# Modulation weights loaded uncast and weighed on VectorE; Hyena's filter made beside the feed-forward

## The chip, the cores and the metric

One Trainium2 chip, all 8 cores, each running the same program on its own part of the batch. The metric is the device time in microseconds of the slowest core. Engines are TensorE (PE; its weight loads are PEld), VectorE (DVE), ScalarE (ACT), GpSimd (POOL) and SyncE (SP), which issues DMAs. A matmul writes to one of eight PSUM banks of 512 fp32 columns.

## The reference, cut to what matters

Two layers on 1024 tokens of width 1024 per core. Layer 0 mixes with a gated convolution and an RG-LRU, then a SwiGLU of width 2816. Layer 1 mixes with latent attention and Hyena's long convolution, then a top-2 SwiGLU of 8 experts.

```python
def adaln(cond, w_mod, b_mod):
    m = jax.nn.silu(cond) @ w_mod + b_mod      # (1024,) @ (1024, 6144)
    return jnp.split(m, 6, axis=-1)            # shift, scale, gate, twice

def hyena_filter(L, w1, b1, w2, b2, w3):
    ...
    hid = jnp.sin(z @ w1.astype(F32) + b1.astype(F32))
    hid = jnp.sin(hid @ w2.astype(F32) + b2.astype(F32))
    hf = hid @ w3.astype(F32)
    ...
    h_fwd = hf[:, :HY_W] * decay
    h_bwd = hf[:, HY_W:] * decay
    k = jnp.concatenate([h_fwd, jnp.zeros((1, HY_W), F32), jnp.flip(h_bwd[1:], axis=0)], axis=0)
    return k / jnp.sum(jnp.abs(k), axis=0, keepdims=True)
```

The six parts of `m` of a layer scale and shift the input of each norm (columns 0 to 15 and 24 to 39 of `mod`, as 48 columns of 128 rows) and weigh what is added to `x` (16 to 23 and 40 to 47). The filter depends on no token: it needs small inputs of its own alone.

## The kernel before

Everything is written by hand: one program for each engine, with semaphores between them (`wait_ge(*at(name, key))` waits for the instruction that carries `sig(name, key)`). An engine goes through its program in order, so what stands behind a wait waits too.

**Stages.** Norm 0 and layer 0's modulation; the convolution (projections on PE, four parts `j`, 70 to 134 us); the RG-LRU (eight parts, to 310); the output projection (to 374); norm 1; the feed-forward in two units `un`, each of 11 steps `jj` (four blocks of 8 matmuls: gate and up for two halves of the tokens; ACT's `Silu` at L1012 and DVE's product at L1337 empty the banks) and 16 blocks of 11 matmuls down (L560), whose banks DVE adds to `x` (L1342), to 645; norm 2; the latents (`p1`, to 742); Hyena's short convolution (`p2`, L1513) with the transposes of `zf` (L697), to 846; the filter (`p3a`, L706 to L721 on PE, L1160 to L1170 on ACT, L1531 to L1569 on DVE), to 945; Hyena's Fourier matmuls (`p3`, L736 and L752), to 1030; values (L766), attention, output projection 1, router and experts.

**Weights.** Cast weights go through a ring of six slots of 8 KB a partition (`ring0` to `ring5`). The list `LOADS` fixes their order, and so the slot of each; load `i` waits until the user of load `i - 6` has signalled (`rfree`). POOL issues them as casts from fp32 to bf16, at L1799. The Fourier tables `Fk`, `Fz` and `iF` are bf16 already and are issued by SP (L1981) into the same ring. POOL also issues `casts(a, b)` (L1818): 36 half matrices of the experts, cast from HBM to HBM, needed by the experts alone. 0 to 4 stand in the RG-LRU, 5 to 7 among the feed-forward's loads, 8 to 21 from its end to the short convolution, 22 to 35 before the attention.

**Modulation.** 24 of the ring's loads are `w_mod`, 12 for each layer, each of 1024 rows and 512 columns (`modw`, `("wm0", g)`, `("wm1", g)`). `adaln` on PE (L481) multiplies 32 blocks of 128 x 128 of each with one bf16 column of `siluc`, into bank 2, 0, 4, 5 or 7, and `modulation` on DVE (L1298 to L1308) adds the bias and makes `gs`. `adaln` stands in five places of PE's program: before the convolution (groups 0 to 3), before the output projection (4 to 9), after the sums of norm 1 (10, 11 and layer 1's 0 to 5), and before the transposes of `zf` (6 to 11).

**The filter.** SP waits for the end of `p2` (all of `zf` transposed and copied), then issues the filter's inputs (L2025), two pairs of tables, and `decay` in eight pieces (L2031), two ahead. PE, ACT and DVE make two small layers with a sine each, 16 products of 64 x 128 with 64 x 512 in fp32 in banks 0 to 5, DVE multiplies them with `decay` into `ymix` (L1556), ACT and DVE take absolute values, and PE sums those (L721) in bank 7 for `rS`.

**Banks.** Block `u` of the feed-forward uses bank `u % 8` and waits for the reader of block `u - 8` (`free_ffn`); so does the output projection.

Of the kernel before, what the change touches and what calls it, by code (L numbers as in the profile page):

```python
# [15 lines left out]
T = 1024  # L16
# [15 lines left out]
for _sem, _events in {  # L32
# [4 lines left out]
    "act_hyena": "Kt zbi", "act_attn": "vt qnk pT dbs", "act_router": "lg hev xev g5e exg", "act_moe": "sgm tev ysq yln yrs", "dve_mod": "mod gs0 gs prm ones",  # L37
# [57 lines left out]
for _g in range(4):  # L95
    LOADS.append(("wm0", _g))
# [3 lines left out]
for _g in range(4, 10):  # L100
    LOADS.append(("wm0", _g))
for _g in range(4):
    LOADS.append(("wo0", _g))
LOADS += [("wm0", 10), ("wm0", 11)]
for _g in range(6):
    LOADS.append(("wm1", _g))
# [8 lines left out]
for _g in range(6, 12):  # L115
    LOADS.append(("wm1", _g))
# [8 lines left out]
FBLK = ((0, 512), (512, 512), (1024, 384))  # L125

# [36 lines left out]
def program(table):  # L163
# [90 lines left out]
    siluc = m.put("siluc", [128, 8], BF16)  # L254
# [29 lines left out]
    ix1 = m.put("ix1", [128, 10], I32)  # L284
    x = m.put("x", [128, 8, T])
# [31 lines left out]
    hd = [m.put(f"hd{i}", [128, T]) for i in range(3)]  # L317

    m.cur = base
    actt0 = [m.put(f"actt{i}", [128, T], BF16) for i in range(11)]  # L320
    sgt0 = [m.put(f"sgt{i}", [128, 512]) for i in range(3)]

# [23 lines left out]
    rS = m.put("rS", [128, 4])  # L346
    base2 = m.cur
    zin = m.put("zin", [33, T])
    fw1 = m.put("fw1", [33, 64])
    fw2 = m.put("fw2", [64, 64])  # L350
    fw3 = m.put("fw3", [64, 1024])
    fb1 = m.put("fb1", [64, 1])
    fb2 = m.put("fb2", [64, 1])
    hid = [m.put(f"hid{i}", [64, T]) for i in range(2)]
    ta = m.put("sin_a", [64, T])
    tb = m.put("sin_b", [64, T])
    ti = m.put("sin_i", [64, T], I32)
    dec = [m.put(f"dec{i}", [128, 512]) for i in range(2)]
    fws = m.put("fws", [64, 1024])
    hz = m.put("hz", [1, 512])  # L360
    hfab = [[m.put(f"hfab{i}_{q}", [128, 512], BF16) for q in range(2)] for i in range(2)]
    hab = [m.put(f"hab{i}", [128, 512], BF16) for i in range(8)]
    m.cur = base2
# [106 lines left out]
    def pe_program():  # L470
        mm, tr = pe.h.matmul, pe.h.transpose

        def adaln(L, g0, g1, bank):

            for g in range(g0, g1):
                pe.wait_ge(*at(rsem(("wm%d" % L, g)), ("wm%d" % L, g)))
                v = rtile(("wm%d" % L, g), 8, 512)
                for oc in range(4):
                    col = g * 4 + oc
                    for kc in range(8):  # L480
                        i = mm(PS[bank][:, col:col + 1], v[:, kc, oc * 128:(oc + 1) * 128], siluc[:, kc:kc + 1],  # L481
                               start=(kc == 0), stop=(kc == 7))
                i.then_inc(*sig("modmm", (L, g), ("rfree", ("wm%d" % L, g))))
# [20 lines left out]
        def out_proj(L):  # L504

            for g in range(4):
                n = ("wo%d" % L, g)
                v = rtile(n, 12, 256)
                for o2 in range(2):
                    oc = g * 2 + o2  # L510
                    for hh in range(2):
                        u = oc * 2 + hh
                        if u >= 8:
                            pe.wait_ge(*at("xup", ("op", L, (u - 8) // 2, (u - 8) % 2)))
                        pe.wait_ge(*at(rsem(n), n))
                        for kc in range(12):
# [4 lines left out]
                            i = mm(PS[u % 8][:], v[:, kc, o2 * 128:(o2 + 1) * 128], ym[kc][:, HS[hh]],  # L521
# [13 lines left out]

        def ffn_unit(un):
            u = un * 60
            jj = 0
            for b, (c0, w) in enumerate(FBLK):
                pair = (("fg", un, b), ("fu", un, b))  # L540
                vs = [rtile(p, 8, w) for p in pair]
                for jc in range(w // 128):
                    for k in range(4):
                        free_ffn(u - 8)
                        pe.wait_ge(*at(rsem(pair[k // 2]), pair[k // 2]))
                        proj(PS[u % 8], k % 2, vs[k // 2], jc * 128, 1).then_inc(
                            *sig("fgu", (un, jj, k), ("rfree", pair[k // 2])))
                        u += 1
                    jj += 1
            for g in range(4):  # L550
                nm = ("fd", un, g)
                v = rtile(nm, 11, 256)
                for o2 in range(2):
                    oc = g * 2 + o2
                    for hh in range(2):
                        free_ffn(u - 8)
# [132 lines left out]
        for tc in range(8):  # L689
            if tc == 7:  # L690
                pe.wait_ge(*at("mod", (1, 24)))
# [1577 lines left out]
```

## Time and profile before

| | us |
|---|---|
| median of 3 runs | 1899.07 (1896.27 to 1899.96) |
| profiled execution, its time | 1906.91 |
| its span on the slowest core, core 4 | 1905.9 |
| spans of the eight cores | 1865.6 to 1905.9 |
| mean granted TensorE clock of core 4 | 0.857 |
| busy: PE, DVE, ACT, POOL | 1381.4, 617.6, 637.9, 265.7 |

The profile is of one execution on core 4. "Busy" of an engine is time inside instructions; the DMA share is the mean busy share of the core's 16 DMA engines, which the packets' overlap can carry over 1. q0 is the queue of casts and other DMAs that POOL issues, q1 that of SP. The clock is the granted share of 2.4 GHz. An "x16" behind a matmul counts entries of the trace; one fp32 matmul makes two.

### The profile page before, as it was taken

To read this page: it belongs to the slowest core of one execution; us is meant where nothing else is said; L and a number is where in the kernel's file an instruction comes from. 1 tells how busy PE (TensorE), PEld (TensorE's weight loads), DVE (VectorE), ACT (ScalarE), POOL (GpSimd) and SP (SyncE) were. 2 spreads that over 40 slices of the span, in tenths; PEclk is the share of its full clock that TensorE was granted. 3 is DMA by queue.
4 is the path that set the end of the run, shared out by engine and by line. 5 is a ranking of instruction groups with operands and counts; after the bars stand their busy time and mean duration, and the time that the engine had idled before them with its cause. 6 is when DMAs were issued, how large, how long until landed. Compare 5 with 4: busy or idle time off the path is not lost.

```text
span 1905.9 us, 18976 instructions; the slowest of 8 cores (1865.6 to 1905.9 us)
## 1 busy us (share of the span) xinstructions
PE 1381.4 (72%) x6804; PEld 631.0 (33%) x6921; DVE 617.6 (32%) x780; ACT 637.9 (33%) x861; POOL 265.7 (14%) x287
## 2 busy tenths in 40 slices
PE   2669881859999866423597899979363989989980
PEld 0223331324444222121243344434031444444440
DVE  0435993221222312502353155442120211112216
ACT  2306882141011434421220555540461222222212
POOL 1022333010000101100003000001013111111103
PEclk9879995969999878755598899999586999999995
DMA  9969958999986899999345999929906175987418
GB/s 182 131 87 134 109 63 107 147 135 129 122 94 64 93 130 130 116 158 133 102 133 76 115 110 108 114 37 152 154 2 170 50 272 176 341 288 279 185 56 264
DMA packets 147916, 259.60 MB, mean 136 GB/s; under 512 B 20867, under 2 KB 100867, under 8 KB 145008
## 3 DMA queue, kind: packets, MB, share of 16 engines
q0 software_dynamic: 121200, 206.87, 68.5%
q1 hardware_dynamic: 26624, 51.51, 9.8%
q8 instruction: 58, 0.95, 0.2%
q14 instruction: 34, 0.28, 0.1%
HBM read 491.35 MB, written 79.72 MB: 300 GB/s over the span
## 4 chain that ended last, share of the span: by engine, by line
PE 56%; DMA 16%; issue 11%; DVE 6%; ACT 6%; SPq 4%; POOL 2%; DVEq 0%; ACTq 0%; POOLq 0%
PE ps L501 13%; PE ps L930 10%; PE ps L521 5%; PE ps L942 4%; PE ps L560 4%; DMA wt<-exw_up,ix 4%; SPq L1981 3%; PE ps L736 3%; PE ps L602 3%; DMA ring<-l_w_mod 2%; PE ps L817 2%; PE ps L815 2%; PE ps L828 2%; PE ps L830 2%; DMA ring<-l_w_in 2%
## 5 line engine op out<-in xcount | busy, mean ns | idle before, releaser
L501 PE MATMUL ps<-h,ring 128*128 128x512 bf16 (+1 forms) x1422 | 343.6, 399 | 69.2 <-DVE ymix L1386 18.5
L930 PE MATMUL ps<-wt,hT 128*128 128x512 bf16 (+1 forms) x1081 | 234.1, 368 | 16.1 <-DMA wt<-exw_up,ix 13.5
L501 PEld LDWEIGHTS ps<-h,ring 128*128 128x128 bf16 (+1 forms) x1456 | 146.9, 102 | 266.8 <-issue 116.9
L930 PEld LDWEIGHTS ps<-wt,hT 128*128 128x128 bf16 x1104 | 107.2, 99 | 122.2 <-issue 24.1
L1752 DVE TENSOR_TENSOR aexp<-sgm,ps 128x512 bf16<-128x512 f32 (+1 forms) x69 | 44.4, 644 | 284.4 <-PE ps L930 223.9
L1215 ACT ACTIVATE pT<-ps 128x1024 bf16<-128x1024 f32 x96 | 98.2, 1024 | 83.5 <-PE ps L817 83.5
L942 PE MATMUL ps<-wt,aT 128*128 128x512 bf16 x490 | 110.8, 379 | 1.7 <-ACT aT L1246 0.8
L977 ACT ACTIVATE sq<-x 128x512 bf16<-128x512 f32 x64 | 34.7, 616 | 219.2 <-PE ps L489 85.8
L1263 ACT ACTIVATE sgm<-ps 128x512 f32<-128x512 f32 (+1 forms) x69 | 38.8, 562 | 196.7 <-PE ps L930 189.4
L521 PE MATMUL ps<-ymix,ring 128*128 128x512 bf16 x376 | 86.2, 390 | 15.3 <-DVE ymix L1622 9.4
L481 PE MATMUL ps<-siluc,ring 128*128 128x1 bf16 x768 | 22.1, 165 | 101.9 <-DMA ring<-l_w_mod 79.5
L489 PE MATMUL ps<-sq,ones_bf 128*128 128x512 bf16 x62 | 30.1, 538 | 73.5 <-ACT sq L977 41.3
L1012 ACT ACTIVATE sgt<-ps 128x512 f32<-128x512 f32 x44 | 26.2, 597 | 159.7 <-PE ps L501 159.7
L560 PE MATMUL ps<-actt,ring 128*128 128x512 bf16 x345 | 75.9, 379 | 0.4
L817 PE MATMUL ps<-qr,kr_all 128*128 128x512 bf16 x192 | 74.2, 387 | 2.3 <-ACT kn L1199 1.2
L815 PE MATMUL ps<-qn,kn 128*128 128x512 bf16 x185 | 71.3, 385 | 2.9 <-DVE at L1610 1.4
L1337 DVE TENSOR_TENSOR actt<-sgt,ps 128x512 bf16<-128x512 f32 x44 | 30.3, 688 | 131.4 <-PE ps L501 131.4
L942 PEld LDWEIGHTS ps<-wt,aT 128*128 128x128 bf16 x506 | 49.5, 98 | 58.1 <-issue 1.0
L1317 DVE TENSOR_TENSOR nt<-x,rstd 128x512 f32<-128x512 f32 x64 | 43.1, 691 | 75.1 <-ACT rstd L982 49.1
L602 PE MATMUL ps<-U,dg 128*128 128x512 f32 x128 | 60.3, 625 | 4.5 <-ACT av L1057 2.9
L828 PE MATMUL ps<-pT,v 128*128 128x512 bf16 x187 | 56.4, 381 | 6.8 <-DVE obs L1618 4.5
L521 PEld LDWEIGHTS ps<-ymix,ring 128*128 128x128 bf16 x384 | 38.4, 100 | 62.7 <-issue 20.1
(276 smaller groups left out, 1861.7 us busy)
## 6 DMA issues: line engine op xcount, KB each, us to landing
ring<-l_w_mod POOLq DMA_DIRECT2D x24, 1024.0 KB, 32.2
exw_gate<-l_exp_gate POOLq DMA_DIRECT2D x12, 1408.0 KB, 67.7
exw_up<-l_exp_up POOLq DMA_DIRECT2D x12, 1408.0 KB, 89.0
yrows<-ysb SPq DMA_DIRECT2D x23, 512.0 KB, 3.0
ring<-l_w_in POOLq DMA_DIRECT2D x11, 1024.0 KB, 13.5
exw_down<-l_exp_down POOLq DMA_DIRECT2D x6, 1536.0 KB, 82.3
exw_down<-l_exp_down POOLq DMA_DIRECT2D x6, 1280.0 KB, 65.0
ring<-l_w_out POOLq DMA_DIRECT2D x8, 768.0 KB, 25.1
```

What stands on the lines that cost most here:

```text
L501: i = mm(out[0:M, :], v[:, kc, col:col + M], H(kc, hh), start=(kc == 0), stop=(kc == 7))
L521: i = mm(PS[u % 8][:], v[:, kc, o2 * 128:(o2 + 1) * 128], ym[kc][:, HS[hh]], start=(kc == 0), stop=(kc == 11))
L560: i = mm(PS[u % 8][:], v[:, kc, o2 * 128:(o2 + 1) * 128], actt0[kc][:, HS[hh]], start=(kc == 0), stop=(kc == 10))
L602: i = mm(PS[7 * j % 4 * 2 + hh], dg[j % 2][:, k, :], U4[:, k + hh * 512:k + (hh + 1) * 512], start=(k == 0), stop=(k == 3))
L736: i = mm(PS[(f % 2) * 4 + 2 * w + part][:], fv[:, c, col:col + 128], SD(part, c) if w == 0 else ZTM(c), start=(c == 0), stop=(c == 7))
L815: mm(PS[2 * pair + hh], kn[hd_ % 2][:, kt * 128:(kt + 1) * 128], qn[hd_ % 2][:, HS[hh]], start=True, stop=False)
L817: i = mm(PS[2 * pair + hh], kr_all[:, kt * 128:(kt + 1) * 128], qr[hd_ % 2][:, HS[hh]], start=False, stop=True)
L828: mm(PS[4 + hh], vt[kt][:, hd_ * 128:(hd_ + 1) * 128], p_[:, HS[hh]], start=(kt == 0), stop=(kt == NKT - 1))
L930: i = mm(PS[v % 2 * 2 + k][:, 0:w], hT[s % 2][:, kc * 128:(kc + 1) * 128], ex(s, (EXG, EXU)[k] + (kc * 1408 + c0) * 2, w), start=(kc == 0) ...
L942: i = mm(PS[6 + hh], aT[s % 2][:, kc * 128:(kc + 1) * 128], ex(s, EXD + (kc * 1024 + hh * 512) * 2, 512), start=(kc == 0), stop=(kc == 10))
L1215: av_(out=pT[k % 4][:], in_=P2[(kt + max(0, min(4, (kt - 1) // 2))) % 2], func=AF.Exp, scale=SC).then_inc(*sig("pT", (hd_, kt)))
L1981: d(out=rtile(name, k, n), in_=src).then_inc(*sig(rsem(name), name, by=16))
```

## The change

Modulation: `w_mod` leaves the ring. SP loads it uncast, 48 loads of 256 rows by 1024 columns (1 MB), into three fp32 buffers `wsb`; DVE weighs each with two instructions (`weigh`: rows times their own element of `siluc`, summed into one of two accumulators `wac` of 128 x 1024), and after four loads PE sums the partitions of each of 8 column blocks with a column of ones (`mod_sums`), 12 groups. Filter: its buffers move into the feed-forward's stage, its matmuls to banks 6 and 7 beside the feed-forward's blocks, which keep banks 0 to 4; bank 5 and 7 take the sums. Output projections use seven banks. The casts leave the feed-forward: 5 to 11 stand behind it. `x` is waited for piece by piece.

```diff
-for _g in range(4):
-    LOADS.append(("wm0", _g))
...
+MODBANK = (2, 2, 7, 7, 7, 5, 5, 5, 5, 5, 5, 5)
+MODCOL = (0, 8, 16, 24, 32, 48, 0, 8, 16, 24, 32, 40)
...
+        def mod_sums(g):
+
+            pe.wait_ge(*at("wgh", (g, 7)))
+            for c in range(8):
+                col = MODCOL[g] + c
+                i = mm(PS[MODBANK[g]][:, col:col + 1], wac[g % 2][:, c * 128:(c + 1) * 128], one1[:], start=True, stop=True)
+            i.then_inc(*sig("modmm", g))
...
+                if n == 1 and hh == 1:
+                    mod_sums(4)
...
-                        if u >= 8:
-                            pe.wait_ge(*at("xup", ("op", L, (u - 8) // 2, (u - 8) % 2)))
+                        if u >= 7:
+                            pe.wait_ge(*at("xup", ("op", L, (u - 7) // 2, (u - 7) % 2)))
+                        if L == 0 and u == 12:
+                            mod_sums(3)
...
+        def filter_step(un, jj):
+
+            if un == 0 and jj in (1, 6):
...
+                for hh in range(2):
+                    mm(PS[6 + hh][0:64, :], (fw1, fw2)[li][0:(33, 64)[li], :], (zin, hid[0])[li][0:(33, 64)[li], HS[hh]],
+                       start=True, stop=True).then_inc(*sig("mlp", (li, hh)))
+            elif un and jj < 8:
+                pe.wait_ge(*at("hid", 1))
+                pe.wait_ge(*at("w3", 1))
+                for k in (2 * jj, 2 * jj + 1):
+                    if k >= 2:
+                        pe.wait_ge(*at("hft", k - 2))
+                    mm(PS[6 + k % 2][:], hid[1][:, jj * 128:(jj + 1) * 128], fws[:, k % 2 * 512:(k % 2 + 1) * 512],
+                       start=True, stop=True).then_inc(*sig("hf", k))
+            elif un and jj == 10:
+                pe.wait_ge(*at("hft", 15))
...
-                        free_ffn(u - 8)
+                        free_ffn(u - 5)
...
+                    filter_step(un, jj)
+                    if jj in ((5, 9), (3, 7, 10))[un]:
+                        mod_sums((5 + (jj - 5) // 4, 8 + (jj - 3) // 3)[un])
...
+                if g == 2:
+                    mod_sums((7, 11)[un])
...
-        pe.wait_ge(*at("silu", 0))
-        adaln(0, 0, 4, 2)
+        mod_sums(0)
+        mod_sums(1)
...
-        adaln(0, 4, 10, 0)
-        pe.wait_ge(*at("mod", (0, 16)))
+        mod_sums(2)
...
-        adaln(0, 10, 12, 4)
-        adaln(1, 0, 6, 5)
...
-        adaln(1, 6, 12, 7)
...
+        def weigh(n):
+
+            g, q = divmod(n, 4)
+            a_, w = wac[g % 2], wsb[n % 3]
+            dve.wait_ge(*at("ws%d" % (n % 3), n))
+            for i in range(2):
+                kc = 2 * q + i
+                if kc == 0:
+                    if g >= 2:
+                        dve.wait_ge(*at("modmm", g - 2))
+                    ts(out=a_[:], in0=w[:, 0, :], scalar1=siluc[:, 0:1], scalar2=None, op0=ALU.mult).then_inc(
+                        *sig("wgh", (g, 0)))
+                else:
+                    dve.wait_ge(*at("wgh", (g, kc - 1)))
+                    stt(out=a_[:], in0=w[:, i, :], scalar=siluc[:, kc:kc + 1], op0=ALU.mult, in1=a_[:],
+                        op1=ALU.add).then_inc(*sig("wgh", (g, kc)))
...
+                if L == 0:
+                    weigh(12 + oc)
...
+                weigh(20 + 14 * un + jj)
+                filter_step(un, jj)
+                if un == 0 and jj == 6:
+                    modulation(0, 40, 48, 5)
...
+                if oc < 3:
+                    weigh(31 + 14 * un + oc)
...
+        for n in range(8):
+            weigh(n)
...
+            weigh(8 + j)
...
-            casts(5 + 2 * un, 7 + un)
...
-        casts(8, 13)
-        modw(1, 6, 8)
+        casts(5, 12)
...
-        casts(13, 17)
-        modw(1, 8, 12)
+        casts(12, 17)
...
+        def mod_weights(n0, n1):
+
+            for n in range(n0, n1):
+                g, q = divmod(n, 4)
+                if n >= 3:
+                    sp.wait_ge(*at("wgh", ((n - 3) // 4, (n - 3) % 4 * 2 + 1)))
+                d(out=wsb[n % 3][:], in_=wview(W["l%d_w_mod" % (g // 6)], q * 256, 2, g % 6 * 1024, 1024)).then_inc(
+                    *sig("ws%d" % (n % 3), n, by=16))
+
         for c in range(8):
-            d(out=x[:, c, :], in_=xv[:, c, :]).then_inc(*sig("xin", c, ("xin", "all"), by=16))
+            d(out=x[:, c, :], in_=xv[:, c, :]).then_inc(*sig("xin%d" % c, 0, by=16))
+            if c in (1, 3, 5):
+                mod_weights(c // 2, c // 2 + 1)
...
+        mod_weights(3, 12)
         sp.wait_ge(*at("u4z", 0))
...
+        fence(sp, "inB", ("pe", "act", "dve", "pool"))
+        mod_weights(12, 20)
+        sp.wait_ge(*at("op", (0, 7, 1)))
...
+            if c == 2:
+                mod_weights(20, 36)
+            if c >= 2:
+                mod_weights(34 + c, 35 + c)
+                sp.wait_ge(*at("hft", 2 * (c - 2) + 1))
+            d(out=dec[c % 2][:], in_=dv[:, c, :]).then_inc(*sig("dec%d" % (c % 2), c, by=16))
+        mod_weights(42, 48)
...
         tables(0, 1)
-        fence(sp, "p2", ("pe", "act", "dve"))
...
+        tables(1, 4)
```

On ACT the filter's steps stand behind the `Silu`s of steps 1, 5, 6 and 10 of unit 0 and 1 to 8 of unit 1. On DVE they stand behind `weigh` in steps 2 to 4 and 7 to 9 of unit 0 (two of the sine's six instructions each) and 0 to 9 of unit 1. `mod_weights(3, 12)` stands on SP behind the 19 constants of L2000; the filter's six inputs and the first two pieces of `decay` are issued behind the output projection. `rS` is taken, and all of layer 1's modulation made, after unit 1.

## Rows read from the trace of the kernel before

**Rows 1.** The chain that ended last, in order of time: start us, us, what

```profile
39.03 31.34 DMA ring<-l_w_in
...
139.01 7.11 PE ps L602 x16
...
311.06 18.64 DMA ring<-l_w_out
...
343.07 10.74 PE ps L521 x49
...
389.81 29.74 DMA ring<-l_ffn_up
...
793.94 45.03 DMA ring<-l_w_mod
...
862.13 28.83 SPq L1981
...
910.52 10.59 DMA dec<-decay
924.02 17.42 PE ps L716 x20
```

**Rows 2.** Stretches: us, busy PE, PEld, DVE, ACT, POOL; PEclk, DMA share, GB/s

```profile
260.00:310.00 50.00, 22.19 (x184) 10.66 (x183) 41.07 (x42) 31.10 (x29) 12.92 (x11) 0.70 0.30 40
310.00:374.00 64.00, 45.28 (x252) 21.17 (x256) 13.23 (x20) 1.89 (x3) 9.49 (x11) 0.81 1.17 152
...
413.00:645.00 232.00, 228.51 (x1034) 103.44 (x1054) 54.15 (x76) 27.48 (x45) 20.59 (x23) 0.99 0.86 103
...
671.00:742.00 71.00, 43.18 (x165) 17.75 (x168) 10.31 (x16) 27.00 (x47) 3.19 (x4) 0.77 1.04 140
742.00:846.00 104.00, 44.19 (x354) 23.50 (x353) 40.30 (x55) 43.37 (x56) 12.10 (x15) 0.72 1.03 131
846.00:945.00 99.00, 36.48 (x72) 12.97 (x74) 26.87 (x42) 16.05 (x24) 0.00 (x0) 0.52 0.78 128
945.00:1031.00 86.00, 84.16 (x376) 37.88 (x384) 41.22 (x64) 13.70 (x20) 2.12 (x3) 0.98 0.41 92
```

**Rows 3.** DMA queues, 26 to 70 us

```profile
q0 software_dynamic: 6051, 6.10, 98.8%
```

**Rows 4.** DMA queues, 1070 to 1190 us

```profile
DMA packets 5139, 13.07 MB, mean 109 GB/s; under 512 B 142, under 2 KB 142, under 8 KB 5131
```

**Rows 5.** DMA queues, 1 to 26 us

```profile
q1 hardware_dynamic: 1725, 4.22, 56.2%
q0 software_dynamic: 1228, 1.24, 37.9%
```

**Rows 6.** DMA queues, 850 to 920 us

```profile
q1 hardware_dynamic: 4850, 5.12, 28.5%
```

**Rows 7.** Timeline of SP's issues, 20 to 80 us: start us, us

```profile
29.94 2.53 SPq L2000 DMA_DIRECT2D n<-l_norm  x2
```

**Rows 8.** Groups by line: out<-in, count; busy us, mean ns; idle before, releaser

```profile
L602 PEld LDWEIGHTS ps<-U,dg 128*128 128x128 f32 x128 | 24.8, 199 | 37.3 <-issue 37.3
...
L481 PEld LDWEIGHTS ps<-siluc,ring 128*128 128x128 bf16 x768 | 21.4, 102 | 103.9 <-issue 103.7
...
L1376 DVE SCALAR_TENSOR_TENSOR cv<-U,conva,cv 128x1024 f32<-128x1024 f32 x8 | 10.3, 1284 | 6.1 <-ACT cv L1034 5.7
```

**Rows 9.** Timeline of ACT, DVE and PE: start us, us, instruction, count, idle before

```profile
54.42 11.40 ACT L995 ACTIVATE h<-nt,mod,gs 128x512 bf16<-128x512 f32 x16 [15.29 <-DVE nt L1317]
...
387.21 11.38 ACT L995 ACTIVATE h<-nt,mod,gs 128x512 bf16<-128x512 f32 x16
...
816.73 1.23 DVE L1524 TENSOR_TENSOR zf<-cvh,zf 128x1024 f32<-128x1024 f32 x1
...
1041.52 11.91 PE L766 MATMUL ps<-ring,ckva 128*128 128x512 bf16 x47 [11.64 <-DMA ring<-l_wv]
```

**Rows 10.** The page's DMA share, tenths in 40 slices of 47.6 us

```profile
DMA  9969958999986899999345999929906175987418
```

More of the change, by code:

```diff
@@ L321, in program @@
     sgt0 = [m.put(f"sgt{i}", [128, 512]) for i in range(3)]
+    fw1 = m.put("fw1", [33, 64])
+    fw2 = m.put("fw2", [64, 64])
+    fb1 = m.put("fb1", [64, 1])
+    fb2 = m.put("fb2", [64, 1])
+    fws = m.put("fws", [64, 1024])
+    hid = [m.put(f"hid{i}", [64, T]) for i in range(2)]
+    dec = [m.put(f"dec{i}", [128, 512]) for i in range(2)]
+    hz = m.put("hz", [1, 512])
+    hfab = [[m.put(f"hfab{i}_{q}", [128, 512], BF16) for q in range(2)] for i in range(2)]
+    wsb = [m.put(f"wsb{i}", [128, 2, 1024]) for i in range(3)]
+    assert m.cur <= 229344 - 8192
+    m.cur = 229344 - 8192
+    wac = [m.put(f"wac{i}", [128, 1024]) for i in (1, 0)][::-1]
+    m.cur = base - 12 * 2048
+    zin = m.put("zin", [33, T])
+    ta = m.put("sin_a", [64, T])
+    tb = m.put("sin_b", [64, T])
+    ti = m.put("sin_i", [64, T], I32)
+    assert m.cur == base - 4 * 2048
+    fw3 = m.put("fw3", [64, 1024])
+    hab = [ym[8 + i // 2][:, i % 2 * 512:(i % 2 + 1) * 512] for i in range(8)]
     m.cur = base
@@ new lines, in filter_taps @@
+        def filter_taps(c):
+            dve.wait_ge(*at("dec%d" % (c % 2), c))
+            for part in range(2):
+                k = 2 * c + part
+                dve.wait_ge(*at("hf", k))
+                tt_(out=SD(part, c), in0=PS[6 + part][:], in1=dec[c % 2][:], op=ALU.mult).then_inc(
+                    *(sig("hft", k) if c else sig("hfz", k)))
+            if c == 0:
+                ts(out=hz[:], in0=PS[6][0:1, :], scalar1=0.5, scalar2=None, op0=ALU.mult).then_inc(*sig("hfz", 2))
+                dve.wait_ge(*at("hfz", 2))
+                for q in range(2):
+                    stt(out=SD(q, 0)[0:1, :], in0=PS[7][0:1, :], scalar=0.5, op0=ALU.mult, in1=hz[:],
+                        op1=ALU.add).then_inc(*sig("hft", q))
@@ new lines, in filter_absmax, with filter_step @@
+        def filter_absmax(c):
+            dve.wait_ge(*at("hfab", (c, 1)))
+            tt_(out=hab[c], in0=hfab[c % 2][0][:], in1=hfab[c % 2][1][:], op=ALU.max).then_inc(*sig("hab", c))
+        def filter_step(un, jj):
+            if un == 0 and jj == 2:
+                dve.wait_ge(*at("fcst", "all"))
+                for part in range(2):
+                    tt_(out=fws[:, part * 512:(part + 1) * 512], in0=fw3[:, 0:512], in1=fw3[:, 512:1024],
+                        op=(ALU.add, ALU.subtract)[part]).then_inc(*sig("w3", part))
+            if un == 0 and jj in (2, 3, 4):
+                filter_sin(0, 2 * jj - 4, 2 * jj - 2)
+            elif un == 0 and jj in (7, 8, 9):
+                filter_sin(1, 2 * jj - 14, 2 * jj - 12)
+            elif un:
+                if jj < 8:
+                    filter_taps(jj)
+                if 2 <= jj <= 9:
+                    filter_absmax(jj - 2)
```

238 lines of the change are left out of this document (81 added, 157 removed).

## The prediction

> **What bounds the kernel now.** I read the stages first, then the chain, then the DMA queues. The chain [rows 1] has four kinds of waiting that the change touches. The first projection waits 31 us for its input weights. The output projection waits 18.6 us for its own, the feed-forward 29.7 us for `ffn_up`, which stands behind eight modulation loads on POOL's queue, and the transposes of layer 1 wait 45 us for the last modulation weights. Then comes Hyena's filter, from 846 to 945 us, where the chain holds SP stuck in its own issues (28.8 us in the longest), 10.6 us of `decay` and 17.4 us of filter matmuls. The stages [rows 2] show the other side. TensorE is busy 228.5 of 232 us in the feed-forward at clock 0.99, so what is put there is paid for. It is busy 36.5 of 99 us in the filter at clock 0.52, so what leaves there comes back in full. And the DMA share is 0.86 or more in the stages from 310 to 846 us; what is idle is the filter's tail, Hyena (0.41) and a seventh of the feed-forward. Before 310 us only 260 to 310 us idles, and nothing is moved into it. The question is thus not how much waiting leaves the chain (125 us of DMA waits and 99 us of filter) but how much of it the 16 DMA engines allow.
>
> **Prices of the DMA.** A cast into SBUF moves 6.10 MB at 98.8% of 44 us, 140 GB/s of what is written [rows 3], so a modulation load (1.05 MB written, 2.1 read) costs 7.5 us, and 24 of them 180 us. Experts' casts from HBM to HBM run at 109 GB/s [rows 4]: 1.44 MB each, 13.2 us. The uncast load is nearest to `x`, also fp32 in 4 KB rows: SP's queue moved 4.22 MB in 56.2% of 25 us, 300 GB/s [rows 5]. So one of the 48 new loads (1.05 MB) costs 3.5 us and all of them 168 us. The change saves hardly any DMA time (12 us); it moves it. Fourier tables have 1 KB rows: 5.12 MB in 28.5% of 70 us, 257 GB/s [rows 6], 4.1 us each.
>
> **Start.** Weights 0 to 2 ride between the pieces of `x`, but 3 to 7 are issued on SP behind 19 constants, whose last is issued at 32.5 us [rows 7]. Five loads of 3.5 us with three buffers, two weighings of 2 x 1.28 us [rows 8] on the way, 16 weight loads of fp32 at half clock (3.4 us) and the small sums put the modulation at about 63 us. Now `h` begins at 54.4 us [rows 9]. The input weights land earlier, since four casts (30 us) no longer stand before them, but `h` becomes the last arrival: **+9 us**, between -5 (the saturated total, 12.6 MB at 300 and 3.1 at 140 GB/s, is 64 us against the 70.4 at which the chain's wait ends) and +20. Weights 8 to 11 are weighed at the end of each part of the convolution, after `ymix` is signalled and while TensorE does the next part's projections (32 matmuls at 0.22 us, 7 us or more): nothing. If they come late, that cover is gone and the next `U` is late by as much.
>
> **Output projection.** No modulation load stands ahead of it on POOL now. The queue was idle before, so 0.79 MB takes 5.6 us and some latency: 9 instead of 18.6 us, **-10** (0 to -12). VectorE gets two passes of 1.28 us after each pair of updates, 2.6 beside 5.3 us of matmuls (24 of the 49 in a 10.74 us piece [rows 1]), and TensorE has seven banks of lead: nothing while the weights are there.
>
> **Entry of the feed-forward.** Its first weights go out behind the output projection's. Then `h`, from 387 us and 11.4 us long [rows 9], is what it waits for: two blocks follow it and full speed is reached at about 399, where it was at 419.7. **-21**, 0 at worst.
>
> **Inside it.** Twenty fp32 matmuls of 512 columns, each two passes in the trace; 16 such take 7.11 us at full clock [rows 1], 40 take 17.8. The 32 sums of `hab` cost 0.8 us. Seven groups of modulation sums have 8 fp32 weight loads of two passes: bounds are 16 x 28 ns, the spacing of the bf16 ones (21.4 us over 768), and 16 x 194 ns (24.8 over 128), the busy time of an fp32 load [rows 8], 0.45 to 3.1 us. I take the middle, 1.7, as these loads have nothing under which to hide: 12 us. Together **+30** (21 to 40); the other five groups add 1 or 2 in gaps. The Trainium skill, "TensorE: Matmul & The Clock Gate", section "Weight-path perf modes", says that fast weight load is off for fp32, with a theory of four times and about two measured; on a spacing of 28 ns that makes 0.9 to 1.8 us a group, an estimate by that page, and 6 to 13 us for seven. Five banks instead of eight leave four blocks, 7 us, between a bank's end and its reuse; VectorE's longest run there (weighing 2.6, two filter steps at most 2.6, two products of half the width 1.3 us, all at 1.28 us for 1024 columns) fits in. DMA from 318 us to its end: output weights 22, gate, up and down 122, 36 modulation loads 126, next layer's and the filter's 40, together 310 of some 340 us. It fits, but VectorE waits in order, so a late weight holds products, banks and TensorE: **+5** (0 to +40).
>
> The feed-forward so ends 9 - 10 - 21 + 30 + 2 + 5 = **15 us later** than the 645 of now.
>
> **Behind it.** The 45 us wait was not all loss: VectorE gives the last `zf` at 818 us [rows 9], and transposes and copies, from 840 to 846 now, would end at 826: -20. The filter's stage goes: -99. Both -119, which would start the attention's first matmuls (L766, now at 1041.5 [rows 9]) 277 us after the feed-forward. But casts 5 to 8 moved behind it, so POOL's queue must carry 17 casts (224 us) and the last projection weights (7.5) there, beside 2.4 MB of context and outputs (9) and 12 tables (49), and then the attention's weights (19): 309 us. The same sum for now (14 casts, 6 modulation loads, 4 tables) gives 266, and the DMA indeed ran full from 645 to about 905 [rows 10]. So the attention starts 309 us behind: **+31** back (0 to +45). Tables share the engines with casts; `iF` may be late, which falls into the same 31. From there on nothing moves: 14 casts (185 us) lie beside 204 us, and the experts are untouched.
>
> Sum: 15 - 119 + 31 = **-73 us**. The profiled execution's own time is 1906.9, so its like would be 1834; the median shown is 1899.1, 7.8 below it, and my number is 1899.1 - 73 = **1826**.
>
> **Rivals.**
> (a) *The casts don't bind* (0.20). Packets can overlap (share 1.17 and 152 GB/s beside the output projection [rows 2]), and SP's transfers may do so with casts. Then the 31 and the 5 fall away: 1790. Against it: every stretch of casts alone holds 109 GB/s.
> (b) *Casts are starved instead* (0.17). SP's transfers took 56.2 against 37.9% while both waited [rows 5]. With modulation loads always queued, casts keep a third: an output weight takes 17 us where TensorE uses it up in 10.7, and gate and up fall behind: 25 to 40 us more before 645: 1860. The Trainium skill, "DMA: Bandwidth & Descriptors", section "Queues, rings and completion order", has the engine go round the queues packet by packet; that rule, with rows of 4 KB against 1 KB, is this case. Against it: six ring slots of lookahead, and weighing takes no more than one load each 5 to 7 us.
> (c) *Slower: a load costs by the bytes written* (0.07). An uncast load writes twice as much; at the cast's 140 GB/s it is 7.5 us, not 3.5. The place is the feed-forward, where VectorE waits for each: 310 + 36 x 4 = 454 us of DMA in 340, +114, and +32 at the start: -73 + 141 = +68, 1967. It decides from 6.4 us a load on. Against it: `x` at 300 GB/s.
> (d) *The filter leaves but its time is not given back* (0.06): Hyena waits for its own tables, which SP issues at full DMA (28.8 us for one issue in the chain). 60 of the 99 us come back: 1880.
> The forecast has 0.50.
>
> **Numbers.** The range takes in the bounds of the forecast's terms: at best -5 - 12 - 21 + 21 + 2 = -15 by 645 and -99 after, 1785; at worst some 42 us more, 1868, which takes in (b) and most of (a). Outside stay (c), (d) and the tails: 1785 to 1868. A measurement can tell about 0.2% (4 us). Faster 0.91, same 0.02, slower 0.07, as (c) alone lies there.
>
> **What would show it.** Right: no wait for `l_w_mod` on TensorE; `h` of the first norm at 60 to 66 us; full speed in the feed-forward at about 397 and its end near 660; weight loads of `wac` spaced near 107 ns; no matmul of the filter behind 700; DMA share above 0.95 from there to the attention, which waits for `l_wv` or `iF` with casts ahead. Wrong: DMA idle in Hyena (a), waits for `l_w_out` and `l_ffn` growing (b), VectorE waiting for `wsb` at landings above 6 us (c), Hyena waiting for `Fk` (d).

## The result and the profile after

The kernel after takes 1887.7 us (median of 8 runs) beside 1896.4 of the kernel before in the same comparison: a ratio of 0.9932, 95% interval 0.9913 to 0.995, some 13 us. It is faster by 0.7%, clear of the interval but small: less than a fifth of what was forecast, and outside the range of 1785 to 1868. The profiled execution took 1889.9 us, its slowest core (core 6) 1888.9. Its cores lie between 1816.2 and 1888.9 us with a mean of 1864.2; before they lay between 1865.6 and 1905.9 with a mean of 1889.5. The mean core gained 25 us, the slowest 17, and the slowest is what counts. In some executions the cores of one die run slower; the ratios leave these out, the medians of the kernel after and of run 7 below do not, and runs 1 and 10 kept only two others each, too few for an interval. A time in us below is to be read with the kernel before of its own comparison: 1896.4 us here, 1906.0 beside runs 1 to 4, 1904.5 beside 5 to 8, 1907.2 beside 9 and 10. Differences to the kernel after in bare us can be off by as much as these differ, so the gain by the ratios stands beside them.

What follows compares core 6 with core 6. The stages of the kernel after, which answer to [rows 2]: us, busy time (count) of PE, PEld, DVE, ACT and POOL, then PEclk, DMA share and GB/s:

```profile
1.00:92.00 91.00, 24.75 (x64) 10.56 (x66) 31.74 (x45) 26.21 (x41) 3.93 (x6) 1.00 0.85 209
260.00:336.00 76.00, 46.94 (x159) 21.30 (x160) 64.62 (x67) 54.03 (x49) 20.93 (x18) 0.80 0.06 11
336.00:408.00 72.00, 46.97 (x204) 21.59 (x208) 28.96 (x32) 1.89 (x3) 9.50 (x11) 0.78 1.06 205
434.00:693.00 259.00, 256.41 (x1198) 120.30 (x1220) 145.34 (x176) 38.88 (x67) 18.79 (x20) 1.00 0.81 170
718.00:799.00 81.00, 45.87 (x169) 18.27 (x171) 10.31 (x16) 27.19 (x48) 1.67 (x2) 0.77 1.00 130
799.00:881.00 82.00, 41.32 (x157) 19.51 (x160) 39.75 (x52) 43.08 (x56) 9.05 (x12) 0.76 0.99 138
881.00:987.00 106.00, 60.45 (x250) 25.99 (x256) 27.46 (x44) 14.06 (x21) 0.78 (x1) 0.79 0.90 154
```

The feed-forward is full, as before: 256.4 of 259 us. The filter's stage is gone. But the Fourier stage behind it (from the first to the last table matmul, 881 to 987 us) has TensorE busy 60 of 106 us; before it took 57 us on this core. The chain says what it waited for there, and elsewhere (start us, us, what; it answers to [rows 1]):

```profile
22.00 6.97 SPq L2057
48.71 14.33 DMA wsb<-l_w_mod
...
336.75 15.36 DMA ring<-l_w_out
...
387.73 7.18 another core or an unknown queue
...
718.75 20.82 DMA ctxk<-ctx_krT
...
780.82 17.65 DMA ckv_out<-ckvn
...
899.03 11.59 another core or an unknown queue
910.87 9.39 PE ps L743 x36
922.85 17.02 another core or an unknown queue
945.92 15.34 another core or an unknown queue
```

The chain can't name the three long waits inside the Fourier stage. The list of TensorE's waits between 860 and 1030 us can (engine, line and what it waited for: us in total, times, longest us):

```profile
PE ps L743 <- DMA ring<-Fz: 27.4, 2, 15.6
...
PE ps L743 <- DMA ring<-Fk: 17.3, 1, 17.3
```

They are 45 us of waiting for the Fourier tables. Line 743 is the table matmul. SP's timeline from 790 to 990 us shows how these were asked for. The first two issues, at 798.7 and 799.2 us, took 0.4 and 0.8 us; each of the other six holds SP 24 to 28 us (start us, us, instruction):

```profile
800.10 25.20 SPq L2026 DMA_DIRECT2D ring<-Fk  x1
825.40 27.74 SPq L2026 DMA_DIRECT2D ring<-Fz  x1
853.23 27.16 SPq L2026 DMA_DIRECT2D ring<-Fk  x1
880.48 24.24 SPq L2026 DMA_DIRECT2D ring<-Fz  x1
904.81 28.20 SPq L2026 DMA_DIRECT2D ring<-Fk  x1
933.10 24.78 SPq L2026 DMA_DIRECT2D ring<-Fz  x1
```

The two DMA queues between 799 and 987 us (packets, MB, share of 16 engines) tell why:

```profile
q0 software_dynamic: 5911, 14.89, 67.9%
q1 hardware_dynamic: 10432, 12.58, 25.7%
```

A packet of SP's queue (q1) costs an engine 0.257 x 188 us x 16 / 10432 = 0.074 us, a packet of the casts (q0) 0.679 x 188 x 16 / 5911 = 0.346 us. A table has 1024 rows of 1 KB, 64 packets for each of the 16 engines. If an engine serves the two queues in turn, a packet of one and a packet of the other, a table takes 64 x 0.42 = 26.9 us, which is what the issues show. By its own packets alone it would take 4.7 us. The Trainium skill, "DMA: Bandwidth & Descriptors", section "Queues, rings and completion order", states that an engine goes round its queues packet by packet. The trace agrees: from 800 to 958 us, while the tables are issued, the queues moved 5803 packets (q0) and 6754 (q1), nearly one for one.

When the casts are through, the engines are no longer full. The end of the Fourier stage and the inverse transform behind it (stretches as above):

```profile
940.00:960.00 20.00, 5.80 (x16) 2.04 (x16) 0.00 (x0) 1.20 (x2) 0.00 (x0) 0.59 0.97 150
960.00:987.00 27.00, 25.39 (x109) 11.23 (x112) 12.36 (x20) 3.58 (x6) 0.78 (x1) 0.91 0.62 203
987.00:1028.00 41.00, 28.04 (x128) 12.60 (x129) 14.28 (x21) 0.00 (x0) 13.02 (x18) 0.90 0.45 67
```

POOL's next load, `l_wq_nope`, waits 176.8 us until a table's matmuls free its ring slot, and `l_wv` is asked for only at 1016.5 us. So the attention does wait for its weights, but with no cast ahead of them (TensorE's waits):

```profile
PE ps L773 <- DMA ring<-l_wv: 12.9, 1, 12.9
```

Where the time went, core 6, before to after, milestone by milestone. A core's RG-LRU starts 27.0 us later (138.5 to 165.5). From there to the output projection it is 2.5 us shorter, from the projection's first matmul to the feed-forward's full speed 6.1 shorter (88.7 to 82.6), the feed-forward 32.5 longer (224.3 to 256.8). So it ends 50.9 us later, at 691.6. From there to the Fourier stage 109.7 us are saved (299.7 to 190.0). From the stage's start to the attention's first matmul 52.3 are lost (94.2 to 146.5), and behind it 9.1 are gained. The sum is -15.6.

### The profile page after: what moved, and what is told of

The parts are those of the page before. It is cut to its first block, busy times and chain, and to the rows that moved or that the text cites. A ratio compares the mean times of both kernels' runs of the same rounds, so it can differ in the third digit from the quotient of the medians.

```text
span 1888.9 us, 18099 instructions; the slowest of 8 cores (1816.2 to 1888.9 us)
## 1 busy us (share of the span) xinstructions
PE 1394.7 (74%) x6226; PEld 634.0 (34%) x6345; DVE 727.9 (39%) x877; ACT 634.6 (34%) x859; POOL 243.6 (13%) x263
## 4 chain that ended last, share of the span: by engine, by line
PE 58%; DMA 13%; ACT 8%; DVE 7%; issue 6%; another core or an unknown queue 3%; SPq 3%; POOL 2%; DVEq 0%; ACTq 0%; POOLq 0%
PE ps L505 14%; PE ps L937 10%; DMA wt<-exw_up,ix 5%; PE ps L527 5%; PE ps L596 4%; PE ps L949 4%; PE ps L743 3%; PE ps L640 2%; PE ps L822 2%; PE ps L824 2%; PE ps L835 2%; SPq L2057 2%; PE ps L837 2%; DVE cvh L1615 2%
## 5 line engine op out<-in xcount | busy, mean ns | idle before, releaser
L505 PE MATMUL ps<-h,ring 128*128 128x512 bf16 (+1 forms) x1422 | 358.5, 406 | 69.8 <-ACT Uh L1165 23.3
L937 PE MATMUL ps<-wt,hT 128*128 128x512 bf16 (+1 forms) x1081 | 236.2, 370 | 17.7 <-DMA wt<-exw_up,ix 15.1
L1319 DVE SCALAR_TENSOR_TENSOR wac<-wsb,siluc,wac 128x1024 f32<-128x1024 f32 x84 | 107.7, 1282 | 43.4 <-DMA wsb<-l_w_mod 38.3
L1819 DVE TENSOR_TENSOR ysb<-ps,g5row 128x512 f32<-128x512 f32 x46 | 31.8, 692 | 83.2 <-PE ps L949 83.2
L640 PE MATMUL ps<-U,dg 128*128 128x512 f32 x128 | 60.2, 624 | 4.5 <-ACT av L1086 2.9
L835 PE MATMUL ps<-pT,v 128*128 128x512 bf16 x190 | 57.1, 381 | 5.7 <-DVE obs L1677 4.3
```

Source lines behind the costliest of these rows:

```text
L505: i = mm(out[0:M, :], v[:, kc, col:col + M], H(kc, hh), start=(kc == 0), stop=(kc == 7))
L640: i = mm(PS[7 * j % 4 * 2 + hh], dg[j % 2][:, k, :], U4[:, k + hh * 512:k + (hh + 1) * 512], start=(k == 0), stop=(k == 3))
L835: mm(PS[4 + hh], vt[kt][:, hd_ * 128:(hd_ + 1) * 128], p_[:, HS[hh]], start=(kt == 0), stop=(kt == NKT - 1))
L937: i = mm(PS[v % 2 * 2 + k][:, 0:w], hT[s % 2][:, kc * 128:(kc + 1) * 128], ex(s, (EXG, EXU)[k] + (kc * 1408 + c0) * 2, w), start=(kc == 0) ...
L1319: stt(out=a_[:], in0=w[:, i, :], scalar=siluc[:, kc:kc + 1], op0=ALU.mult, in1=a_[:], op1=ALU.add).then_inc(*sig("wgh", (g, kc)))
```

## The experiments

**Theory A** after these rows: the parts of the change add up, and the largest single part of the miss is the tables, which now stand beside the casts with no filter stage to cover them. **Rivals**: the tables are late because the DMA has too much to move before the attention, so order can't help; or because the casts stand closer together on POOL, with or without the filter. For the start: SP's late issue of modulation halves against a saturated DMA. "Casts 12 to 21" below are tensors of the experts' weights, numbered as in POOL's calls of `casts`.

**1. Casts 12 to 21 moved behind the attention's weights.** Order only.

```diff
-        casts(12, 17)
-        casts(17, 22)
 ...
-        casts(22, 36)
+        casts(12, 36)
```

> The changed kernel with the experts' casts 12 to 21 issued behind the attention's weights (with 22 to 35) instead of at the start of the short convolution. In the changed kernel SP needs 24 to 28 us to issue each Fourier table, and Hyena's Fourier stage takes 106 us instead of the 57 us of the kernel before. Theory A (the casts from HBM to HBM starve SP's tables): each table is issued in under 5 us, the stage takes 57 to 65 us, and the attention starts 45 to 60 us earlier than in the changed kernel; the casts then all lie beside the attention (24 of them, 317 us beside 204), so the experts' first weights are later and most of the gain is given back there: 1870 to 1895 us. Rival B (the tables themselves are slow, 1 KB rows, whatever runs beside them): the stage stays above 95 us and issues above 20 us each. Rival C (Hyena is held by something else, such as the ring's slots): stage unchanged with issues short.

Measured: its profiled execution has a slowest core of 1918.5 us, 30 more than the kernel after and above the 1870 to 1895 expected. The Fourier stage fell to 55.0 us (mean of the cores; 103.6 in the kernel after), and SP's issues of the tables no longer held it:

```profile
788.82 0.39 SPq L2024 DMA_DIRECT2D ring<-Fk  x1
789.31 0.57 SPq L2024 DMA_DIRECT2D ring<-Fz  x1
789.99 3.12 SPq L2024 DMA_DIRECT2D ring<-Fk  x1
793.20 3.83 SPq L2024 DMA_DIRECT2D ring<-Fz  x1
```

So the casts were what made the tables late, and rival B, tables slow by themselves, is out. But all 48 us and more were lost again: the second output projection waited for its weights, queued behind 24 casts (TensorE's waits, 1000 to 1420 us):

```profile
PE ps L527 <- DMA ring<-l_w_out: 86.3, 1, 86.3
```

**2. The same casts earlier instead.** Casts 5 to 8 go into the RG-LRU stage, 9 to 21 right behind layer 1's input weights.

```diff
-        casts(0, 5)
+        casts(0, 9)
 ...
-        casts(5, 12)
+        casts(9, 22)
 ...
-        casts(12, 17)
-        casts(17, 22)
```

> The changed kernel with four casts more in the RG-LRU (0 to 8 instead of 0 to 4), where its DMA stands idle from 260 to 336 us (share 0.06), and the other 13 (9 to 21) directly behind the layer-1 loads, none at the short convolution. Theory A (total DMA work behind the feed-forward is what holds Hyena): 53 us of DMA less there, the queue of casts is empty at about 870 us, the stage takes 60 to 75 us instead of 106, the attention starts 30 to 45 us earlier, and all of it is kept: 1840 to 1860 us. Rival B (tables slow by themselves): stage above 95 us, at most 10 us gained. Rival D (the early casts delay the output projection's weights instead): its first matmul more than 10 us later, and the sum within 10 us of the changed kernel.

Measured: 1845.4 us, ratio to before 0.9675 (0.9631 to 0.9719), 42 us less than the kernel after (49 by the ratios), within the 1840 to 1860 expected. The Fourier stage takes 60.6 us in the mean, and this time the gain stays: from the Fourier stage's end to the experts is 443 us, as in the kernel after (448). SP's issues are long only while the casts last, until about 880 us (its timeline, core 6):

```profile
845.32 30.85 SPq L2024 DMA_DIRECT2D ring<-Fk  x1
876.26 7.87 SPq L2024 DMA_DIRECT2D ring<-Fz  x1
884.22 4.98 SPq L2024 DMA_DIRECT2D ring<-Fk  x1
```

From 850 to 871 us, beside the casts, the two queues move packet for packet (packets, MB, share of 16 engines):

```profile
q0 software_dynamic: 749, 2.04, 81.4%
q1 hardware_dynamic: 748, 0.76, 18.9%
```

The total that the kernel moves is the same as in the kernel after, so the place of the bytes matters: four of the tensors fit into the RG-LRU stage, whose DMA was partly idle (share 0.06 from 260 to 336 us), and the others are through before most tables are due. What this run doesn't separate is how much comes from either: the four tensors also take some 53 us of DMA work (4 x 13.2) out of the stretch between feed-forward and attention. No run keeps all 17 casts there and changes only their order against the tables.

**3. POOL's first input weights held until modulation half 4 has landed.**

```diff
+        pool.wait_ge(*at("ws1", 4))
         for p in range(3):
             load(("inA", p), ...)
```

> The changed kernel with POOL's three casts of the first projection's weights held until modulation load 4 has landed. In the changed kernel the first norm's h begins at 79.8 us (54.4 before) on the slowest core, since x and the modulation loads share the DMA engines with those casts. Theory A (order of arrival: what h needs comes last there, and 11 us of norm stand behind it): h begins at 60 to 70 us and the RG-LRU's first matmul is 8 to 18 us earlier, 1872 to 1882 us. Rival B (the DMA is full from 2 to 80 us, so only the total counts): the input weights now land last, later by what h is earlier, and the first matmul of the RG-LRU moves by less than 5 us.

Measured: 1873.0 us, 0.9826 (0.9793 to 0.9859), 15 us less than the kernel after (20 by the ratios). `h` of the first norm starts at 69.1 us in the mean instead of 78.9, the RG-LRU 7.8 us earlier. That is theory A, with the RG-LRU just below its 8 to 18.

**4. The output projection's weights asked for one part earlier.**

```diff
+            if j == 6:
+                for q in range(4):
+                    load(("wo0", q), ...)
```

> The changed kernel with the output projection's four loads issued behind part 6 of the RG-LRU instead of part 7, into the idle DMA. In the changed kernel TensorE waits 15.4 us for them and 7.7 us more within the projection. Theory A (they share the engines with modulation loads 12 to 14, which SP issues 2 us later, and lose): both waits go, the feed-forward starts 20 to 26 us earlier and so does all up to its end; kept to the end at least half: 1862 to 1878 us. Rival B (modulation load 12 is then what is late, and VectorE holds the projection): the projection still takes over 55 us. Rival E (the time comes back in Hyena, as the casts behind the feed-forward bound the attention's start): feed-forward's end 20 us earlier, attention's start less than 8 us earlier.

Measured: 1879.7 us, 0.986 (0.9842 to 0.9878), 8 us less than after (14 by the ratios), just above the 1862 to 1878 expected. The projection starts at 330.8 instead of 348.6 us in the mean (-18), but the feed-forward ends only 12 us earlier, and 6.5 are left at the attention. The last is rival E's sign; what takes the 6 us before the feed-forward's end no run shows.

**5. The modulation's half of the change alone.** The kernel after, with the filter back in its own stage, its constants, decay and tables in SP's order of before.

```diff
-                    filter_step(un, jj)
...
-        mod_weights(12, 20)
...
-                mod_weights(20, 36)
...
-        mod_weights(42, 48)
+        mod_weights(12, 48)
...
-        tables(1, 4)
+        fence(sp, "p2", ("pe", "act", "dve"))
...
+        tables(1, 3)
...
+        tables(3, 4)
```

> Half of the change alone: the modulation of the kernel after (uncast halves, weigh, mod_sums, casts as there, 5 banks), but Hyena's filter back in its own stage ahead of the Fourier matmuls, with its constants and the tables in SP's order of before. Theory A (the parts add up; the tables are late only because the stage that covered them is gone): start and output projection stay about 25 us behind the kernel before, the feed-forward takes 221 + 12 (seven groups of sums) = about 235 us, transposes without their 20-us modulation, filter stage 99 us again, Fourier stage back at 57 to 65 us. Sum against the kernel before: +25 + 12 - 20 - 10 = 0 to +15, a time of about 1900 to 1925 us. Rival B (the tables are late because the casts now stand together on POOL, whatever SP does): the Fourier stage stays at 90 us or more, time 1940 or more. Rival C (the filter's work beside the feed-forward costs nothing there, all 36 us are the sums'): the feed-forward stays at 255 us or more.

Measured: 1931.2 us, 1.014 (1.0085 to 1.0195): slower than before, and by more than the 1900 to 1925 expected. The Fourier stage is back at 57.1 us, although SP's issues of two tables held it 29 and 31 us, as they lay under the filter stage (its timeline):

```profile
871.41 28.93 SPq L2123 DMA_DIRECT2D ring<-Fk  x1
900.39 31.04 SPq L2123 DMA_DIRECT2D ring<-Fz  x1
```

**6. The filter's half alone.** The kernel before, with the filter beside the feed-forward on banks 6 and 7, products on five banks.

```diff
-                        free_ffn(u - 8)
+                        free_ffn(u - 5)
...
+                    filter_step(un, jj)
...
-        fence(sp, "p2", ("pe", "act", "dve"))
...
-        tables(1, 3)
...
-        tables(3, 4)
+        tables(1, 4)
```

> The other half alone: the kernel before with its modulation and its casts, but the filter made beside the feed-forward on banks 6 and 7 with the products on five banks, and the filter's stage gone. Theory A (the parts add up, the tables lose their cover): start as before; feed-forward 221 + 18 to 24 = about 242 us; filter stage (99 us) gone; Fourier stage 57 + 30 to 50 us of waits for tables, since the casts of wqn, wqr and the expert weights stand in the DMA queues as in the kernel after. Sum -99 + 21 + 40 = about -40: 1850 to 1875 us. Rival B (no starving without the change's own order of casts): Fourier stage about 57 to 65 us and pV 70 us or more ahead of before: 1815 to 1840 at most if nothing is given back. Rival C (given back at experts): pV 40 us or more ahead, time as before.

Measured: 1869.8 us, 0.9812 (0.977 to 0.9854). From the output projection's first matmul to the end of the feed-forward it takes 334 us (mean) against 313, and the Fourier stage takes 99.9. The waits for tables are there with the old modulation too (TensorE's waits, core 6, 840 to 1060 us):

```profile
PE ps L739 <- DMA ring<-Fz: 21.7, 2, 12.7
PE ps L739 <- DMA ring<-Fk: 18.6, 1, 18.6
```

**7. The three orders (2, 3, 4) together.**

> The kernel after with the three earlier edits together: casts of the expert weights 0 to 8 in the RG-LRU stage and 9 to 21 right behind layer 1's input weights; POOL's first input weights held until modulation half 4 has landed; output weights of layer 0 asked for after part 6. Alone they took 42, 15 and 8 us off the kernel after (1887.7). Theory A (three separate waits): about 1823 us, 1812 to 1835. Rival B (they share one resource: casts that come earlier crowd the weights that come earlier): 1835 to 1850, with the output projection's first matmul not ahead of the 341 to 353 us of after by more than 15 us.

Measured: 1824.3 us, 0.9554 (0.9496 to 0.9612), as theory A of three separate waits expected: 42 + 15 + 8 = 65 us off the kernel after, 63 found. That closeness is luck: by the ratios the three alone make 49 + 20 + 14 = 83 us and together 72, with an interval of 11 us either way, so most of it adds up and a small overlap can't be ruled out.

**8. And modulation halves 3 to 6 between the small constants.**

```diff
         for i, (t, src) in enumerate(consts):
             ...
+            if i in (2, 6, 10, 14):
+                mod_weights(2 + (i + 2) // 4, 3 + (i + 2) // 4)
-        mod_weights(3, 12)
+        mod_weights(7, 12)
```

> As the run with the three orders, and SP issues modulation halves 3 to 6 between the 19 small constants instead of behind them. Theory A (at the start SP's issue of constants, until 48 us, holds back halves 3 and 4): h of the first norm starts 4 to 10 us earlier than in the run with the three orders, time 4 to 10 us less. Rival B (the DMA engines set when halves land, since 5 MB of x and 8 halves share them): h starts within 2 us of that run, time the same.

Measured: 1816.5 us, 0.9545 (0.9505 to 0.9586). `h` starts at 66.2 instead of 69.1 us and the RG-LRU at 149.4 instead of 156.1. `h` gains 2.9 us, less than theory A's 4 to 10 and more than rival B's 2. In time the two runs can't be told apart by their intervals. It is the fastest version found, 71 us under the kernel after.

**9. The filter's half alone with the casts early.** As 6, with the casts as in 2, and all behind the modulation weights 6 and 7 of layer 1.

```diff
-            casts(5 + 2 * un, 7 + un)
 ...
-        casts(0, 5)
+        casts(0, 9)
 ...
-        casts(8, 13)
         modw(1, 6, 8)
+        casts(9, 22)
 ...
-        casts(13, 17)
         modw(1, 8, 12)
-        casts(17, 22)
```

> The filter's half alone (modulation as before), and the expert casts as in the kernel with the casts early: 0 to 8 in the RG-LRU stage, none in the feed-forward, 9 to 21 behind layer 1's input weights and the first two modulation weights. Alone the filter's half took 35 us off (1869.8), and its Fourier stage still lasted 95 to 105 us. Theory A (the casts beside the tables starve them, whichever way the modulation is made): Fourier stage 56 to 66 us, time 1820 to 1840, so at most a few us behind or ahead of the best version with the modulation changed (1816.5). Rival B (the uncast modulation is needed for it: with modulation weights on POOL too, 14 casts ahead of modulation weights 8 to 11 delay the transposes or the feed-forward): transposes wait, p3 starts 20 us or more later than in the filter's half alone, time 1850 or more.

Measured: 1929.2 us, 1.013 (1.0105 to 1.0156); rival B. The Fourier stage is 55.0 us, but the transposes wait for modulation weights queued behind the casts (TensorE's waits, core 2, 700 to 970 us):

```profile
PE ps L481 <- DMA ring<-l_w_mod: 113.6, 4, 92.5
```

The output projection starts 16 us late too (343.3 against 327.4 in the mean): its weights stand behind nine casts and several modulation weights. So this is what the modulation's half is good for: it costs 27 us alone, but it takes 24 loads off POOL's queue, so that the casts can go early without standing before modulation weights. Other places for the casts beside the old modulation were not tried.

**10. Five banks instead of eight in the kernel before, nothing else.**

> The kernel before with the feed-forward's products on five PSUM banks instead of eight, nothing else. The half with the filter beside the feed-forward took 22 us more there, of which its matmuls are 18.6 by the rows of before. Theory A (five banks cost nothing, ScalarE and VectorE read a bank long before its turn comes): feed-forward as before within 2 us, time within 0.3% of before. Rival B (each of the 22 groups of the gate and up products waits for the bank five back): 5 to 30 us more in the feed-forward, time 0.3 to 1.5% more.

Measured: from the projection's first matmul to the end of the feed-forward it takes 313 us in the mean, as before, and the profiled execution takes 1899.1 us. Five banks alone cost nothing that these show.

Means of the eight cores in the profiled executions, us from milestone to milestone (first matmul of a stage; "end of FFN" is the start of the last matmul down, and its column begins at the output projection's first matmul; the Fourier stage runs from its first to its last table matmul):

| kernel | start to RG-LRU | to output proj. | to end of FFN | to Fourier stage | Fourier stage | mean span |
|---|---|---|---|---|---|---|
| before | 139.1 | 188.3 | 313.2 | 296.9 | 57.0 | 1889.5 |
| after | 163.4 | 185.2 | 339.2 | 186.7 | 103.6 | 1864.2 |
| 1 casts behind | 162.5 | 184.8 | 340.3 | 187.3 | 55.0 | 1904.3 |
| 2 casts early | 163.4 | 184.4 | 339.9 | 187.7 | 60.6 | 1810.2 |
| 5 modulation alone | 163.8 | 185.0 | 319.4 | 292.9 | 57.1 | 1910.1 |
| 6 filter alone | 139.3 | 187.7 | 334.5 | 201.2 | 99.9 | 1852.1 |
| 8 orders, constants | 149.4 | 166.1 | 343.7 | 187.8 | 60.2 | 1791.8 |

## Why the prediction missed

The halves add up within their intervals: +26.7 us (5) and -34.7 us (6) against the 1904.5 of before in their comparison make -8, known to some 13 us, beside the -13 (-9.5 to -16.5) of the change. On core 6 the forecast of -73 and the measured -15.6 lie 57 us apart. Of these, 18 come from the start, 22 from the output projection and the entry of the feed-forward, and 31 from what lies between feed-forward and attention; the feed-forward itself cost 4.5 less than forecast, and 9 came back behind the attention. Against the prediction's steps:

- **Start, +9: mis-sized; it was +27 on core 6** (+24 in the mean). Two assumptions failed. The chain shows SP in its constants (6.97 us in one issue), and the first half behind them went out at 48.2 us, not at 32.5 [rows 7]; and the DMA, which the prediction counted as 64 us of work, was full until 80 us (share 0.97), with POOL's input weights taking engine time from the halves. Holding those back gave 7.8 us at the RG-LRU, and halves between the constants 6.7 more beyond the three orders. The upper bound of the step, +20, was too low as well.
- **Output projection, -10: wrong in size**, -2.5 up to its first matmul. The weights still took 15.36 us, against 17.08 on this core before (18.64 on core 4 [rows 1]). The queue was called idle, and it was (share 0.06 until 336 us), but 1.9 us behind POOL's request, at 338.7 us, SP began to issue three modulation halves of 1 MB, and from 336 to 356 us its queue took 42.8% of the engines and POOL's 45.3%. No run takes these halves away, so that they are what delays the weights is argued and not shown. Inside the projection another wait of 7.2 us appeared in the chain, which the list of TensorE's waits puts down to `l_w_out`. Asking earlier (4) gives 18 us there.
- **Entry of the feed-forward, -21: gained in part, and half of that spent** on that wait: 6.1 us for projection and entry together.
- **Inside the feed-forward, +30 and +5: right**, 32.5 us measured. The filter is 21 of them (6), against 18.6. The modulation's part can't be read from run 5 alone, since its figure up to the end of the feed-forward (+6 in the mean) has the shorter entry in it. A group of modulation sums was 1.84 us, taken as 1.7 between 0.45 and 3.1 (PE timeline):

```profile
474.25 1.84 PE L484 MATMUL ps<-one,wac 128*128 128x1 f32 x16
```

The row's 16 matmuls give a spacing of 115 ns. The estimate from the Trainium skill, "TensorE: Matmul & The Clock Gate", section "Weight-path perf modes", was 0.9 to 1.8 us, and the row lies just above its upper end. The fourfold theory behind that end is stated there for fp8, while the 28 ns that it was applied to are of bf16 weights.

- **Filter's stage and transposes, -119: right in kind**, -109.7. The difference is in the stage ahead: the outputs (`ckv_out`) take 17.7 us in the chain, beside the casts, where they took 9.5 on this core before; the context takes 20.8 where it took 19.6.
- **DMA gives back, +31: the step that failed.** It was a sum of engine time up to the attention, and treated the order inside it as free ("Tables share the engines with casts; `iF` may be late, which falls into the same 31"). The sum was of the right size: from the end of the feed-forward to the attention the engines did 300 us of work (shares times lengths), beside the 309 of the forecast. But the attention started 336.5 us behind the feed-forward, and not when the sum was paid. A table beside casts doesn't get through in the 4.1 us of its own work, since it gets one packet for each packet of a cast, 24 to 28 us. So TensorE waited 45 us for tables, the ring's slots came free late, the last loads were asked for late, and the engines lay half idle (0.62 and 0.45) from 960 us on. The Fourier stage and what follows gave back 52 us. That is rival (d), held at 0.06, and its reason against the forecast stood in the chain of before: SP stuck 28.8 us in one issue [rows 1]. Runs 1, 2, 5 and 6 show it: the waits vanish without casts beside the tables and vanish with the filter stage as cover, and appear with either modulation.
- **The casts bind the attention's start: not as forecast.** The attention waited 12.9 us for `l_wv`, as was said for "right", but the casts ahead of it had been through for some 50 us. Run 2 has four casts less behind the feed-forward, and the attention's start comes 42 us earlier (mean). (The casts that the change moved behind the feed-forward are 5 to 7; the prediction says 5 to 8, and counts 17 and 14 rightly.)
- **The slowest core**: the prediction took one core for all. The sum for core 6 is -15.6 us, the mean core's -25.3.
- **The range** was said to take in the bounds of the terms, and didn't: -15 with the -119 and nothing given back makes 1765, not 1785, and with every term at its upper bound the time would be about 1927, not 1868. The measured time lies between those.

Of the rivals, (d) came, with its mechanism; its 1880 is near the measured 1888 by luck in part, since 60 us coming back in place of the 31 would make 1855. (b) came in part, at the output projection (the 15.4 and 7.2 us), though not in the feed-forward, which ran full; (c) did not: SP's queue moved 27.88 MB in 34.0% of 259 us of the feed-forward, 317 GB/s, 3.3 us a load. (a) did not: the engines were full (0.97 or more) from 718 to 960 us, and behind that they idled only because the last loads were asked for late.

What stays open: why the cores lie 73 us apart in the profiled execution of the kernel after where they lay 40 apart before. In five other executions of that kernel the spread is between 38 and 74 us. It is 70 in run 3 and 61 in run 2, and less in runs 1 (30), 4 (29), 5 (43) and 6 (44); no run isolates it.

## What to carry to other kernels

When two DMA queues compete, don't only add up their times: work out what each transfer gets by packets. A transfer in small packets that is wanted now, beside casts in costly packets that are wanted later, gets a fraction of the engines (here 18.9 to 25.7%), and the stage that was removed may have been its cover. A cost on one path can still pay by the queue that it empties, if the order of what is left on that queue is changed with it: here the change as made brought 0.7%, and the same work in another order 4.5%.

## What was not expected of the hardware

- An SP issue of a 1 MB table with 1 KB rows lasts 24 to 31 us while casts from HBM to HBM are under way and two tables stand ahead of it (the first two took 0.4 to 1.1 us), and 0.4 to 3.8 us without casts (run 1), so everything behind it on SP is late too.
- Packets of the casts cost an engine 0.346 us, those of the tables 0.074 us, between 799 and 987 us. A queue with a quarter of the engine time moved nearly as many MB (12.58) as one with two thirds (14.89).
- A 0.79 MB request took 15.4 us on engines that had been idle, where 3 MB of modulation halves went out on the other queue 1.9 to 5.1 us behind it. That the halves are the reason was not isolated.
